# A transformer stack on one core: three gaps in SBUF in front of the weight, input and feed-forward tiles

**Trace summary.** One profiled execution on the slowest core, in us unless ns is written; L12 is line 12 of the kernel. 1 busy time (PEld: TensorE's weight loads), 2 busy tenths in 40 slices (PEclk: granted clock), 3 DMA queues, 4 the chain that ended last, 5 costly groups with the idle time before them and its releaser, 6 DMA issues. The chain is left out here.

```text
span 2913.7 us, 47309 instructions
## 1 busy us (share of the span) xinstructions
PE 2827.3 (97%) x20443; PEld 2624.9 (90%) x20443; DVE 1796.8 (62%) x2467; ACT 1492.0 (51%) x2011; POOL 26.5 (1%) x41
## 2 busy tenths in 40 slices
PE   8999999999998999999999999999999999999999
PEld 7998978999986999999998988989999899998898
DVE  5557756566566656555678655566556655656655
ACT  6447435455455545443575634454454544544643
POOL 1000000000000000000001000000000000000000
PEclk9999999999999999999999999999999999999999
DMA  6555115555552556555452455555555555554553
GB/s 231 184 175 162 52 44 186 187 166 181 188 161 87 179 188 203 190 188 171 138 182 92 145 169 194 188 173 188 188 177 176 170 188 187 182 189 150 196 189 129
DMA packets 370110, 489.12 MB, mean 168 GB/s; under 512 B 15424, under 2 KB 329186, under 8 KB 369776
## 3 DMA queue, kind: packets, MB, share of 16 engines
q1 hardware_dynamic: 368944, 485.90, 51.9%
q0 software_dynamic: 640, 0.20, 0.0%
q10 hardware_dynamic: 320, 0.01, 0.0%
HBM read 485.02 MB, written 1.05 MB: 167 GB/s over the span
## 5 line engine op out<-in xcount | busy, mean ns | idle before, releaser
L873 PE MATMUL work<-input_hi,weights_hi 128*128 128x256 f32 x3424 | 959.5, 280 | 1.8 <-DVE weights_lo L241 1.7
L876 PE MATMUL work<-input_hi,weights_lo 128*128 128x256 f32 x3424 | 956.2, 279 | 0.0
L875 PE MATMUL work<-input_lo,weights_hi 128*128 128x256 f32 x3424 | 955.9, 279 | 0.0
L231 DVE TENSOR_TENSOR weights_lo<-weights_raw,weights_hi 128x2048 fp32r<-128x2048 f32 (+2 forms) x282 | 629.5, 2235 | 320.1 <-ACT weights_hi L211 319.6
L873 PEld LDWEIGHTS work<-input_hi,weights_hi 128*128 128x128 f32 x3424 | 643.6, 188 | 6.8 <-DVE weights_lo L241 2.1
L875 PEld LDWEIGHTS work<-input_lo,weights_hi 128*128 128x128 f32 x3424 | 643.5, 188 | 4.4
L876 PEld LDWEIGHTS work<-input_hi,weights_lo 128*128 128x128 f32 x3424 | 643.5, 188 | 0.0
L215 ACT ACTIVATE weights_hi<-weights_raw,params 128x512 fp32r<-128x512 f32 (+2 forms) x736 | 462.0, 701 | 329.7 <-DMA weights_raw<-in_ffn_w_in 164.0
L211 ACT ACTIVATE weights_hi<-weights_raw 128x2048 fp32r<-128x2048 f32 (+2 forms) x282 | 524.0, 1864 | 169.3 <-DMA weights_raw<-in_ffn_w_up 101.1
L241 DVE SCALAR_TENSOR_TENSOR weights_lo<-weights_raw,params,weights_hi 128x512 fp32r<-128x512 f32 (+2 forms) x736 | 492.6, 733 | 168.6 <-ACT weights_hi L215 168.5
L334 PE MATMUL acc<-weights_hi,hidden_hi 128*128 128x512 f32 x880 | 349.6, 397 | 7.5 <-DVE hidden_lo L1049 5.7
(11 more groups left out here) (565 smaller groups left out, 3462.3 us busy)
## 6 DMA issues: line engine op xcount, KB each, us to landing
weights_raw<-in_ffn_w_gu SPq DMA_DIRECT2D x176, 512.0 KB, 4.7
weights_raw<-in_ffn_w_in SPq DMA_DIRECT2D x176, 512.0 KB, 4.7
weights_raw<-in_ffn_w_down SPq DMA_DIRECT2D x66, 1024.0 KB, 4.9
weights_raw<-in_w_in SPq DMA_DIRECT2D x44, 1024.0 KB, 5.3
weights_raw<-in_ffn_w_out SPq DMA_DIRECT2D x44, 1024.0 KB, 4.9
weights_raw<-in_a_w_in SPq DMA_DIRECT2D x29, 1024.0 KB, 5.5
weights_raw<-in_ffn_w_gate SPq DMA_DIRECT2D x44, 512.0 KB, 3.9
weights_raw<-in_ffn_w_up SPq DMA_DIRECT2D x44, 512.0 KB, 5.0
```

What stands on the lines that cost most here:

```text
L231: last = self.nc.vector.tensor_tensor(self.wl[:, n % SLOTS, 0:kc * cols], raw, self.wh[:, n % SLOTS, 0:kc * cols].bitcast(F32), ALU.subtract)
L873: nc.tensor.matmul(o, wh[:, k, ms], K.hi[:, c, :], start=(c == 0 and m == 0), stop=False, skip_group_check=True)
L875: nc.tensor.matmul(o, wh[:, k, ms], K.lo[:, c, :], start=False, stop=False, skip_group_check=True)
L876: last = nc.tensor.matmul(o, wl[:, k, ms], K.hi[:, c, :], start=False, stop=(c == DC - 1), skip_group_check=True)
```

**Old kernel.**

| | before |
|---|---|
| median of the runs, us | 2920.57 |
| span of the profiled execution, us | 2913.7 |
| TensorE matmul busy | 2827.3 us (97%) |
| TensorE weight load busy | 2624.9 us (90%) |
| VectorE busy | 1796.8 us (62%) |
| ScalarE busy | 1492.0 us (51%) |
| DMA, mean | 168 GB/s |
| granted TensorE clock, mean | 0.996 |

**Task.**

```python
def swiglu(x, w_gu, w_down):
    gate, up = jnp.split(x @ w_gu, 2, axis=-1)
    return (jax.nn.silu(gate) * up) @ w_down
...
x = x + 0.5 * swiglu(rms_norm(x, ffn1_norm[l]), ffn1_w_gu[l], ffn1_w_down[l])   # 1024 -> 2 x 2816 -> 1024
h = rms_norm(x, mix_norm[l]) @ a_w_in[i]
...
```

**Change tried.**

`align(512)` lays a gap tile that nobody reads or writes, so that the next tile starts at a multiple of 512 bytes of a partition. It is called ahead of `weights_lo` (which `weights_raw` and `weights_hi` follow at a distance of 40960 bytes, a multiple of 512), ahead of `input_hi` and `input_lo`, and at the end of the lasting tiles, where the tiles of the stages begin. No instruction, no order and no size of an operand changes; addresses do.

```diff
         self.block = None
+        self.align(512)
         self.wl = self.sb("weights_lo", [P, SLOTS, SLOT], F32R)
         self.raw = nc.alloc_sbuf_tensor_at("weights_raw", [P, SLOTS, SLOT], F32, offset=nc.sbuf_base - SLOTS * SLOT * 4)
         self.wh = self.sb("weights_hi", [P, SLOTS, SLOT], F32R)
         self.const = self.sb("const", [P, CONST_COLS])
         self.x = self.sb("x", [P, NT, D])
         self.h = self.sb("h", [P, DC, T])
+        self.align(512)
         self.hi = self.sb("input_hi", [P, DC, T], F32R)
         self.lo = self.sb("input_lo", [P, DC, T], F32R)
...
         self.head_rows = self.sb("ssm_rows", [P, 3, SH])
+        self.align(512)
...
+    def align(self, size):
+        gap = -(-(-self.nc.sbuf_base // 32) * 32) % size
+        if gap:
+            self.sb("gap", [P, gap // 4])
```

**After the run.** Slower: a run takes 0.81% more time than it did.

The changed kernel takes 2941.49 us (median of four runs, 2940.62 to 2943.21) against 2920.8 us before. The ratio on record is 1.0081, with a 95% interval of 1.0069 to 1.0093 (these two medians alone give 1.0071): it is slower. The span of the profiled execution grew from 2913.7 to 2938.8 us, by 25.1 us.

What follows compares the result with a forecast made beforehand. The prediction took TensorE's matmuls, busy for 97% of the span, to bound the kernel. With no term on the path it went from 2920.6 us less nothing to 2919 us, range 2872 to 2932.

Steps and rivals of the forecast that it cites:

- TensorE bounds the kernel: Whole kernel: TensorE's matmuls are busy for 97% of the span, and in a feed-forward step for all of it.
- the two groups that split the weights: Weight splitting: VectorE and ScalarE wait about 489 us there, so their gain or loss of some per cent stays hidden.
- the pace would stay: TensorE's matmuls: starts of tiles do not set the pace, 116.8 ns per 256 columns; within 0.2% given 0.49.
- two products before the change: Feed-forward: 96 matmuls moving the input and 24 moving weights, 116.8 and 116.0 ns per 256 columns, both 9% over 106.7.
- the term put at nothing: Pace of TensorE's matmuls, on the path: the change was to take nothing off 2920.6 us.
- The way to slower: All matmuls: same residue, more colliding reads, pace 118.1 ns, 1.1% of 2827 us, ending at 2952 us; slower by over 0.2%: 0.18.
- The way to faster: Both feed-forward products: only a full 512 counts, pace falls to 106.7 ns, time near 2680 us; chance about 0.1.

**Why the prediction was wrong.**

The main cause: the gap ahead of the inputs put them at the same place modulo 512 bytes as the weights, and TensorE's 256-column matmuls, with the input moving and weights stationary, went from 116.8 to 119.9 ns from start to start. With that gap alone left out, the kernel took 2904.26 us, a ratio of 0.9954 to before instead of 1.0081. The gap ahead of the feed-forward tiles pulled the other way: it put the hidden product at the weights' place, and the 512-column matmuls, with weights moving, went from 232.1 to 227.9 ns. Thirteen thousand matmuls that lose 3.1 ns outweigh 2,400 that gain 4.2. Below, the distance of two tiles is the start of the moving one minus that of the stationary one, modulo 512 bytes.

- That TensorE bounds the kernel, and that only the pace of the matmuls could move the time, was right: its busy time grew by 29.7 us and the span by 25.1, while the two groups that split the weights kept their means (2235 ns on VectorE, 1864 and then 1863 ns on ScalarE).
- That the pace would stay, so that the sum has no term on the path and ends at 2919 us, was wrong, and this is the step that failed. It rested on two products before the change, one with its moving tile 160 past a multiple of 512 and one with it 128 past, at the same excess per column. From that the prediction concluded that starts do not matter. Of a start by itself the runs bear that out; but the two products also differed in columns, in roles and in the distance between the operands (32 and 384), and nothing in them spoke of distance 0, where the change puts both. By the paces measured and the counts of matmuls, the term put at nothing came to 41 us of loss on the input matmuls and 10 us of gain on the hidden product. Shifting all tiles together, so that every distance stays, changed nothing (ratio 0.9995); putting weights, inputs and feed-forward tiles all at 32 or all at 128 past a multiple, so that the distances are 0 as in the changed kernel and no start lies on a multiple, gave the changed kernel's loss (1.0102 and 1.0087).
- The way to slower that the prediction named, tiles at the same residue and reads of both operands that meet more often, is the direction that came true for the larger group; that reads meet is not shown. Its price, 1.1% on all matmuls and 2952 us, was taken from a stretch whose tiles do not lie at the same residue (distance 480); in truth the input matmuls lost 2.7% and the 512-column ones gained 1.8%. That 2952 us comes within 11 us of the measured time is luck. A slowdown of over 0.2% was given a chance of only 0.18.
- The way to faster, a full multiple of 512 that brings the pace to one column per cycle of the 2.4 GHz level, 106.7 ns for 256 columns, did not occur: the fastest input matmuls of any kernel here took 113.5 ns, in nine steps with the input 192 past a multiple of 512 and the weights on one.

The Trainium skill, page "SBUF — State Buffer", section "A bandwidth-pool intuition that's wrong (but worth ruling out)", gives TensorE a second independent read port for loading weights beside the one of the moving operand. If that is taken to mean that the place of one operand does not matter to the other, the measurements do not agree: with distances of 0 or 256 the weight load of the input matmuls is recorded at 192 ns instead of 188, and they are 3 ns further apart.

What stays open: by what mechanism the distance acts, and why distance 0 slows 256-column matmuls and speeds 512-column ones. That it goes with the columns and not with the roles is seen in mixers that move weights past a stationary input: from distance 480 to 0, stretches of 256 columns went from 118.3 to 119.9 ns and stretches of 512 columns from 233.3 to 226.9. Distance is not the whole rule either: with the input at distance 192, the same tiles ran at 113.5 ns in nine steps and at 117.8 in 82, and what picks between the two was not found. The 9% by which the pace before the change is above 106.7 ns is not explained.

**What to carry to other kernels.**

A padding is not an alignment to a good number but a choice of distances between tiles that the same instruction reads; before padding, list for each product which tile moves, which is stationary and how many columns move, and try the distance for each product by itself. A change that makes a round number of everything can gain in one product and lose in another, as here with 10 us against 41 us. And where a kernel's time shifts by a per cent after an unrelated tile was added, compare the distance from matmul to matmul in the two timelines first.

**What the runs showed of the hardware.**

- The pace of float32r matmuls depends on where the moving and the stationary tile lie relative to each other, not on either start. For 256 columns with the input moving: 116.7 to 116.8 ns at a distance of 32, 113.5 or 117.8 at 192, 119.9 at 0 and 256. For 512 columns with weights moving and the hidden product stationary: 227.9 ns at distance 0, 232.1 ns at 384.
- Which way distance 0 acts goes with the columns: with weights moving and the input stationary, from 480 to 0, 118.3 to 119.9 ns at 256 columns and 233.3 to 226.9 at 512.
- Whether VectorE and ScalarE work at the same time hardly shows in it: 116.6 ns with neither and 116.9 ns with both, before the change.
- The addresses of one tile matter to 1.3% of the kernel: with the input 0 or 32 past a multiple of 512, and all else alike, the ratios to the kernel before were 1.0081 and 0.9954.
